# Two row buffers for each gathered block of U rows, and GpSimd's gathers ahead of its subtraction

### What does this kernel compute?

```python
q = (xt @ wq).reshape(t, 8, 2, 128)
sc = einsum('thcd,hcnd->thcn', q, keys)
v1, i1 = top_k(sc[:, :, 0], 16); v2, i2 = top_k(sc[:, :, 1], 16)
best, ci = top_k((v1[..., :, None] + v2[..., None, :]).reshape(t, 8, 256), 16)
e = i1[ci // 16] * 128 + i2[ci % 16]        # 128 experts for each token
g = softmax(best)
# for each block of 128 tokens
hid = einsum('td,tkd->tk', xx, u[e])
act = gelu(hid) * gg
out = einsum('tk,tkd->td', act, v[e])
```

### What was edited?

Each gathered block gets a second row buffer. Gather n goes to buffer n % 2, with a semaphore of its own, and waits for the dot of gather n - 2. GpSimd issues the two gathers of step j before the subtraction for step j + 1. The second buffer takes the place of the column tables, which move into the first 128 columns of each row of the `side_hi` and `side_lo` tiles; these columns belong to the gathered tokens and are read by no matmul here. Since V's high parts later overwrite those places, ScalarE waits for the last gate matmuls before it writes them. The second row buffer lies where two of the six accumulator tiles are loaded later, so those two loads now stand behind the stores of the last gates and one load of V, and wait for the last dots.

```diff
@@ -504,7 +503,7 @@
                 self.u_hi.append(sb(f"u_hi{n}", [P, C, P], R))
                 self.u_lo.append(sb(f"u_lo{n}", [P, C, P], R))
             self.row_hot = sb("row_hot", [P, 2, 8, NK])
-            self.col_gate = sb("col_gate", [P, 2, 8, NK])
+            self.found_odd = sb("found_odd", [P, GB, D])
             self.hid = sb("hid", [P, 2, TD])
             self.row_t = sb("row_t", [P, P])
             self.col_t = sb("col_t", [P, P])
...
@@ -898,7 +897,7 @@
                 score_item(n - 1)
 
 
-def hidden(nc, block, sem, m, x_hi, x_lo, x_first, iota, iota16, ident, uT_d, u_d, v_d, score_d, hid_d, gate_d,
+def hidden(nc, block, sem, m, x_hi, x_lo, x_first, iota, iota16, ident, side_hot, uT_d, u_d, v_d, score_d, hid_d, gate_d,
            pick_v, pick_act, blocks=TB):
 
 
...
@@ -928,7 +927,9 @@
     EARLY_Q = TD // STAGE - 1
     EARLY_T = EARLY_Q * STAGE
     u_raw, u_hi, u_lo = m.u_raw, m.u_hi, m.u_lo
-    hid, stage, row_hot, col_gate, score, found = m.hid, m.stage, m.row_hot, m.col_gate, m.score, m.found
+    hid, stage, row_hot, score = m.hid, m.stage, m.row_hot, m.score
+    found = (m.found, m.found_odd)
+    col_gate = [side_hot[1][:, :, 0:NK], side_hot[0][:, :, 0:NK]]
 
     cand = score.rearrange("p (h x) (y b) -> p h (x y) b", x=2, b=K)
     top, top_ix, top_ixf, pick_part, expert = m.top, m.top_ix, m.top_ixf, m.pick_part, m.expert
...
@@ -959,7 +960,7 @@
     turned = sem("turned")
     tables = sem("tables")
     kept = sem("kept")
-    found_in = [sem("found_in0"), sem("found_in1")]
+    found_in = [[sem("found_in0"), sem("found_odd_in0")], [sem("found_in1"), sem("found_odd_in1")]]
     dotted = m.dotted
     late_in = [sem("late_in0"), sem("late_in1")]
     late_dotted = m.late_dotted
...
@@ -1065,7 +1066,7 @@
             act.wait_ge(hot_ok, j - NO_GATES + 1)
             for i in range(TOK):
                 t = s * TOK + i
-                last = act.activation(col_gate[:, s % 2, i], col_gate[:, s % 2, i], ACT.Copy,
+                last = act.activation(col_gate[s % 2][:, i], col_gate[s % 2][:, i], ACT.Copy,
                                       scale=g_t[:, t:t + 1])
             last.then_inc(col_ok, 1)
 
...
@@ -1108,6 +1109,7 @@
                 if phase < GB:
                     continue
                 if last and s == SLOTS - 1:
+                    act.wait_ge(gate_mm, j - NO_GATES + 1)
                     high_first_v()
                 if phase > GB and s % PER == 0:
                     act.wait_ge(stage_out[s // PER], 16 * PARTS * (tb - GB))
...
@@ -1135,13 +1137,13 @@
 
         def gather(g, n):
 
-            if n:
-                pool.wait_ge(dotted[g], n)
-            else:
+            if n >= 2:
+                pool.wait_ge(dotted[g], n - 1)
+            elif n == 0:
                 pool.wait_ge(kept, g + 1)
-            pool.indirect_dma_start(found[:, g], None, u_d,
+            pool.indirect_dma_start(found[n % 2][:, g], None, u_d,
                                     bass.IndirectOffsetOnAxis(ap=pick_u[:, g, n:n + 1], axis=0))\
-                .then_inc(found_in[g], 16)
+                .then_inc(found_in[g][n % 2], 16)
 
         def gather_late(g, n):
             if n:
...
@@ -1157,11 +1159,11 @@
 
             for s in range(SLOTS):
                 j = tb * SLOTS + s
-                if not (last and s == SLOTS - 1):
-                    low_u(j + 1, s + 1)
                 for g in range(GB):
                     if LAG[g] <= j < LAG[g] + PICKS - LATE[g]:
                         gather(g, j - LAG[g])
+                if not (last and s == SLOTS - 1):
+                    low_u(j + 1, s + 1)
                 if last:
                     for g, n in late_picks(s):
                         gather_late(g, n)
...
@@ -1184,8 +1186,8 @@
             j = (tb - GB) * SLOTS + s
             if not (early and s < 2):
                 dve.wait_ge(gate_mm, j - 1)
-            for hot, picked in ((row_hot, row_t), (col_gate, col_t)):
-                last = dve.tensor_tensor(hot[:, s % 2],
+            for hot, picked in ((row_hot[:, s % 2], row_t), (col_gate[s % 2], col_t)):
+                last = dve.tensor_tensor(hot,
                                          iota[:, :].unsqueeze(1).to_broadcast([P, TOK, NK]),
                                          picked[:, s * TOK:(s + 1) * TOK].unsqueeze(2)
                                          .to_broadcast([P, TOK, NK]), ALU.is_equal)
...
@@ -1396,8 +1398,8 @@
 
         def dot(g, n):
 
-            dve.wait_ge(found_in[g], 16 * (n + 1))
-            dve.scalar_tensor_tensor(out=found[:, g], in0=found[:, g], scalar=1.0, in1=x_first[:, g],
+            dve.wait_ge(found_in[g][n % 2], 16 * (n // 2 + 1))
+            dve.scalar_tensor_tensor(out=found[n % 2][:, g], in0=found[n % 2][:, g], scalar=1.0, in1=x_first[:, g],
                                      op0=ALU.mult, op1=ALU.mult,
                                      accum_out=pick_act[:, g, bass.ds(n, 1)]).then_inc(dotted[g], 1)
 
...
@@ -1494,7 +1496,7 @@
                     pe.wait_ge(gate_ok, j - NO_GATES)
                 pe.wait_ge(col_ok, j - NO_GATES + 1)
                 for t in range(TOK):
-                    mm = pe.matmul(gate_ps[:, t], row_hot[:, s % 2, t], col_gate[:, s % 2, t],
+                    mm = pe.matmul(gate_ps[:, t], row_hot[:, s % 2, t], col_gate[s % 2][:, t],
                                    start=True, stop=True)
                 mm.then_inc(gate_mm, 1)
 
...
@@ -2058,14 +2060,22 @@
             cols = slice(n * NK // 4, (n + 1) * NK // 4)
             sp.dma_start(gate_d[TD // STAGE - 1, :, cols], m.stage[:, 1, cols]).then_inc(m.last_out[n > 0], 16)
 
-        for n in range(DENSE):
-            if n == 2:
+        def load_acc(n):
+            if n == BANKS:
                 sp.wait_ge(m.gate_mm, DENSE * 16)
+            elif n == 4:
+                for g in range(GB):
+                    sp.wait_ge(m.dotted[g], PICKS - m.late[g])
             sp.dma_start(acc[:, n], h_d[(GB + n) * P:(GB + n + 1) * P]).then_inc(acc_in[n >= BANKS], 16)
+
+        for n in range(4):
+            load_acc(n)
         sp.wait_ge(m.gate_ok, DENSE * 16)
         for n in range(4):
             store_last(n)
         load_v(1, 0)
+        for n in range(4, DENSE):
+            load_acc(n)
         for s in range(2):
             sp.wait_ge(m.hid_out[s], 16 * ALL_STEPS // 2)
         load_act(1, 1)
...
@@ -2350,6 +2360,8 @@
 
 
 
+            with ExitStack() as plain:
+                side_hot = [plain.enter_context(nc.sbuf_tensor(name, [P, C, T], F)) for name in ("hot_odd", "hot_even")]
             side_hi = sb("side_hi", [P, C, T], R)
             side_lo = sb("side_lo", [P, C, T], R)
             ident = sb("ident", [P, P])
...
@@ -2389,7 +2401,7 @@
             with nc.Block() as block:
                 route(nc, block, sem, m, side_hi, side_lo, x_first, ident, x, w_out, norm2_g, wq, keysT, h_d, uT,
                       score_d)
-                hidden(nc, block, sem, m, side_hi, side_lo, x_first, iota, iota[:, 0:K], ident, uT, u, v, score_d,
+                hidden(nc, block, sem, m, side_hi, side_lo, x_first, iota, iota[:, 0:K], ident, side_hot, uT, u, v, score_d,
                        hid_d, gate_d, pick_v, pick_act)
                 weigh(nc, block, sem, m, side_hi, side_lo, v, hid_d, gate_d, h_d, pick_v, pick_act, out)
 
```

More of the change, by code:

```diff
@@ L94, in project @@
         copied = sem("copied")
-        sq_ok = sem("qk_sq_ok")
         qss_ok = sem("qss_ok")
@@ L472 @@
     "out_ok", "acc_in0", "dotted1", "late_dotted1", "last_out1", "hid_out1", "a_in1", "first_lo_dve",
-    "stage_out1", "found_in1", "late_in1", "picked1", "acc_in1",
+    "stage_out1", "found_in1", "found_odd_in0", "found_odd_in1", "late_in1", "picked1", "acc_in1",
 )
```

### Where does the old version spend its time?

The page is one execution under the profiler, slowest core; times in us unless marked ns, Lnnn a source line. Parts: engine busy times, 40 slices in busy tenths (PEclk is TensorE's granted clock), DMA queues, the critical chain, the costliest instruction groups (busy, mean ns, idle before and its releaser), DMA issues.

```text
span 3282.7 us, 44092 instructions
## 1 busy us (share of the span) xinstructions
PE 3156.5 (96%) x17090; PEld 2853.3 (87%) x17090; DVE 2203.3 (67%) x3558; ACT 1221.4 (37%) x1899; POOL 1682.1 (51%) x843
## 2 busy tenths in 40 slices
PE   8999889899999999999999999998999999999997
PEld 6888778778899999999999999986888888888886
DVE  3513788444485777788888887764776667666665
ACT  4223567331122236555655665652222222121210
POOL 3420100112125565555555555746878787777773
PEclk9999999999999999999999999999999999999999
DMA  4364432321126776777766767997988787878784
GB/s 142 120 220 138 101 78 65 122 77 49 52 96 203 234 223 233 252 245 243 245 234 243 249 243 239 316 343 291 329 298 303 288 306 272 306 276 306 260 305 150
DMA packets 254403, 713.66 MB, mean 217 GB/s; under 512 B 21792, under 2 KB 79904, under 8 KB 247584
## 3 DMA queue, kind: packets, MB, share of 16 engines
q1 hardware_dynamic: 180512, 443.00, 39.6%
q0 software_dynamic: 73728, 268.47, 23.4%
HBM read 577.18 MB, written 134.22 MB: 217 GB/s over the span
## 4 chain that ended last, share of the span: by engine, by line
PE 58%; DMA 10%; DVE 7%; POOL 3%; issue 2%; ACT 1%; SPq 0%; DVEq 0%; POOLq 0%; ACTq 0%
PE banks L2294 27%; PE banks L1484 19%; DMA found<-in_u,pick_u 6%; PE banks L866 5%; PE banks L1497 3%; PE banks L845 2%; DVE found L1400 2%; DMA gate_in<-gate_d 2%; POOL u_lo L1133 1%; DVE col_gate L1188 1%; DMA v_raw<-in_v 1%; PE banks L874 1%; DVE row_hot L1188 1%; POOL found L1142 1%; DMA score<-in_u,pick_u 1%
## 5 line engine op out<-in xcount | busy, mean ns | idle before, releaser
L1400 DVE SCALAR_TENSOR_TENSOR found<-found,x_first 128x1024 f32<-128x1024 f32 x237 | 406.3, 1724 | 230.9 <-DMA found<-in_u,pick_u 229.9
L1133 POOL TENSOR_TENSOR u_lo<-u_raw,u_hi 128x1024 fp32r<-128x1024 f32 x127 | 357.5, 2815 | 357.4 <-ACT u_hi L1062 357.0
L1484 PE MATMUL banks<-side_hi,u_hi 128*128 128x384 f32 x2048 | 529.3, 339 | 0.0
L1484 PE MATMUL banks<-side_lo,u_hi 128*128 128x384 f32 x2048 | 521.1, 335 | 0.0
L1484 PE MATMUL banks<-side_hi,u_lo 128*128 128x384 f32 x2048 | 520.8, 335 | 0.0
L2294 PE MATMUL banks<-side_hi,act_hi 128*128 128x512 f32 x1488 | 459.9, 390 | 9.6 <-POOL act_lo L2174 7.3
L2294 PE MATMUL banks<-side_lo,act_hi 128*128 128x512 f32 x1488 | 459.2, 390 | 0.0
L2294 PE MATMUL banks<-side_hi,act_lo 128*128 128x512 f32 x1488 | 459.1, 390 | 0.0
L1142 POOL DMA_INDIRECT found<-in_u,pick_u x237 | 341.2, 1440 | 183.8 <-DVE found L1400 149.8
L2113 ACT ACTIVATE side_hi<-v_raw 128x2048 fp32r<-128x2048 f32 x62 | 119.0, 1919 | 783.6 <-DMA v_raw<-in_v 700.6
L2199 DVE TENSOR_TENSOR acc<-acc,banks 128x1024 f32<-128x1024 f32 x192 | 234.1, 1220 | 258.2 <-PE banks L2294 248.7
(11 more groups left out here) (241 smaller groups left out, 5415.3 us busy)
## 6 DMA issues: line engine op xcount, KB each, us to landing
u_raw<-in_uT SPq DMA_DIRECT2D x128, 512.0 KB, 3.5
v_raw<-in_v SPq DMA_DIRECT2D x63, 1024.0 KB, 10.4
hid_d<-hid SPq DMA_DIRECT2D x128, 384.0 KB, 5.1
gate_d<-stage SPq DMA_DIRECT2D x48, 1024.0 KB, 8.2
act_in<-hid_d SPq DMA_DIRECT2D x63, 768.0 KB, 8.3
gate_in<-gate_d SPq DMA_DIRECT2D x31, 1536.0 KB, 14.8
w_raw<-in_w_in SPq DMA_DIRECT2D x5, 2048.0 KB, 9.4
k_hi<-k_hi_d SPq DMA_DIRECT2D x32, 256.0 KB, 7.9
```

The source lines that it names most:

```text
L1133: pool.tensor_tensor(u_lo[s % 2][:, :, :], u_raw[:, :, :], u_hi[s % 2][:, :, :].bitcast(F), ALU.subtract).then_inc(u_lo_ok, 1)
L1400: dve.scalar_tensor_tensor(out=found[:, g], in0=found[:, g], scalar=1.0, in1=x_first[:, g], op0=ALU.mult, op1=ALU.mult, accum_out=pick_act ...
L1484: mm = pe.matmul(hid_ps[:, s % 2, half, 0:W], w[s % 2][:, ch], x[:, ch, GB * P + half * W:GB * P + (half + 1) * W], start=n == 0, stop=n = ...
```

### How long did it take before?

| what | value |
|---|---|
| median of 3 runs | 3286.35 us (3284.21 to 3294.93) |
| the profiled execution's own time | 3284.46 us |
| its span in the trace | 3282.7 us |
| PE busy | 3156.5 us (96%) |
| DVE busy | 2203.3 us (67%) |
| POOL busy | 1682.1 us (51%) |
| ACT busy | 1221.4 us (37%) |
| granted TensorE clock, mean | 0.985 |

### What happened to the run time?

Faster: a run takes 1.1% less time than it did.

With the change the kernel takes 3249.86 us (median of 4 runs, 3248.0 to 3250.92), against 3286.7 us before (4 runs, 3284.21 to 3294.93). The ratio is 0.9889 with a 95% interval of 0.9876 to 0.9903, a gain of 32 to 41 us. The profiled execution took 3249.3 us, with a span of 3247.5 us and a mean granted TensorE clock of 0.988 (before 0.985).

The account below looks back on a forecast made before the run. TensorE was taken to bound the kernel, waiting in gate steps for tables VectorE made late. Four groups 22 us, plus last group 3, minus 1 at the end, gave 24 us of 3286: 3262 us, range 3251 to 3278.

Parts of the forecast that it names:

- 22 us for four groups: In the gate steps, four groups of 16 were to give back 5.5 of the 6.6 us each loses.
- 3 us for the last group: The last group loses about 8 us; its late gathers keep one buffer, so only 3 us were counted as gained.
- a cost of 1 us at the end: At the end of the gate steps, ScalarE waits for the last gate matmuls, about 1 us more.
- The count: From the step at 1343.85 us to the last, 80 steps need 808.8 us; 843.3 passed, about 34 us lost.
- the moved accumulator loads cost nothing: Two accumulator loads moved behind the V load cost nothing, since VectorE waits for the gates until 2230.53 us anyway.
- the freed dot wait: In the gate steps, a gather no longer waits for the dot before it, removing VectorE's 156.1 us wait for rows.
- the earlier issue: In the gate steps, gathers are issued an estimated 8 us earlier, so rows lie ready when VectorE comes.
- The forecast's way to a slower kernel: GpSimd stands at a late dot before subtracting, TensorE waits 1 us in 80 steps: 3342 us; chance of slower 0.03.

### Why was the prediction wrong?

The kernel before took 3286.7 us; 3262 us was forecast, with a range of 3251 to 3278, and 3249.86 us was measured, a ratio of 0.9889 (0.9876 to 0.9903). The direction and the place were right; the gain, forecast at 24 us, was 36.8 us. The mechanism held in the main, and what failed is the size of its terms: 22 us for four groups, where 25.5 were measured, 3 us for the last group, where 6.5 were, and a cost of 1 us at the end that did not show.

**The main cause.** From step 32 of the 128 steps on, one for each slice of U and counted in groups of 16, VectorE builds the one-hot tables that TensorE's gate matmuls need. In the kernel before it stood at the dots until gathered rows had landed, so that its heavy ranking steps made the tables late. The rows were late because GpSimd issued each pair of gathers behind its subtraction, and the subtraction waits for a rounded U slice that comes at TensorE's pace. With the gathers moved ahead of the subtraction, and nothing else, the kernel took 3262.37 us, and the 64 steps from 48 to 112 took 648.2 us instead of 673.7, exactly as with the full change. With the second row buffers and the old order it took 3275.17 us, and those 64 steps 670.6 us. With both undone and the rest of the change kept, it took 3283.06 us, not to be told from the kernel before. VectorE's waits for these rows over the four groups (1360 to 2033 us) go with it: 91.1 us before, 31.0 with the order alone, 79.1 with the buffers alone, 23.0 with both.

**Where the lost time was.** The forecast counted steps: 80 of them at 10.11 us need 808.8 us, and 843.3 passed, so about 34 us were lost. The changed kernel gave 32.0 us of them back between steps 32 and 127 (994.94 us to 962.98). The count was right, and so was the choice to go by the distance of steps: from 1360 to 2033 us TensorE's busy time in the kernel before is 654.4 of 673 us, which shows only 18.6 us of waiting, while its groups there each took 6.4 us longer than in the changed kernel. The Trainium skill, Perfetto Trace Analysis, section Identifying the Most-Contended Engine, says that matmul busy time is a poor measure of how near a kernel is to its limit, because matmuls are pipelined. The trace agrees that it is a poor measure of the lost time here.

**The step that failed: what the groups would give back.** The forecast let four groups give back 5.5 of 6.6 us each, 22 us, because single steps with ranking and a slowed dot stay longer than 10.11 us. They gave 25.5 us, all but 0.3 us a group of what they had above the undisturbed pace. Such long steps are still there: in the changed kernel a table build beside the subtraction takes 3.42 us where one alone takes 1.22. But only a group's sum counts once VectorE may run ahead, and its busy time in the changed kernel was 144.0, 149.6 and 147.2 us in three groups of 162. It arrives at a group's end up to 11.2 us early. An added 0.68 us of VectorE work in each of the 96 steps cost nothing measurable (3250.79 us), partly because other VectorE operations then got shorter. The Trainium skill, SBUF — State Buffer, section Who interferes with whom, says that VectorE operations with two SBUF inputs and GpSimd operations that read SBUF lock each other out, and that the second blocks until the first is done. The trace is in line with it: a build of 1.22 us beside a subtraction of 2.40 us would take 3.62 us at most, and it took 3.42. One dot of the kernel before took 3.69 us, a little more than this sum.

**The last group.** The forecast gave it 3 of about 8 us, since its late gathers, 19 more into the score tile, keep one buffer. It gave 6.5 us. Two buffers alone gave 7.5 us there, and the order alone nothing. What bound this group before was in the main the ring of one-buffered early gathers (issue, landing, dot, next issue), 10.9 to 11.2 us a turn where a step takes 10.11. With the order alone another ring holds it at 159.2 us: the late gather stands behind the subtraction, this behind the early gathers, and they behind a dot that VectorE reaches only after the late row before; it took 22.4 us for two steps, where 20.2 are needed. The second buffer opens both. That the late gathers keep one buffer was given too much weight: they still make VectorE wait, 37.9 us in 15 waits, but the group is only 1.0 us longer than fifteen undisturbed steps.

**The cost at the end.** The forecast took off 1 us for ScalarE's wait for the last gate matmuls. The rounding of V does begin 1.0 us later after the last step, but from that step to the end it is 1087.02 us against 1087.09. That the moved accumulator loads cost nothing fits too. Both are only as sure as single executions are: the four experiments' kernels, with the same code in this stretch, took 1086.7 to 1089.9 us for it. Why neither shows is open; that VectorE waits for the gates anyway, as the forecast had it, was not tested by itself.

**The part of each half.** The forecast named the freed dot wait first and the earlier issue second. In the four groups it is the reverse: freeing the dot wait alone took that wait from 75.0 us to 0.6 and won 3.1 us. What the second buffer adds to the order is 12.5 us by the medians (3262.37 and 3249.86). In the steps 10.1 us of it show: 6.6 in the last group and 3.5 before step 48. My own theory in the experiments, that neither half works without the other, fell too.

**The other side.** The forecast's way to a slower kernel was GpSimd standing at a late dot in front of the subtraction. With the full change TensorE waits for no low part in any step. With the order alone this path is real but small: GpSimd stood up to 8.9 us at a dot, TensorE waited 4.3 us in 7 waits for the low part, the longest 1.4 us, and the steps up to 48 took 3.5 us more. In the four groups GpSimd stood at dots for 211.7 us and TensorE did not wait, since GpSimd was idle nearly as long before (269.5 us, now 276.3 in all). The priced 1 us in each of 80 steps is far off in either case.

By the sum, 32.0 us replace the forecast's 24, and 3286.7 - 32.0 is 3254.7, inside the range. So the mis-sized terms alone do not carry the time out of the range. The measured median lies 4.8 us lower still, 1.1 us below the range. Of this, 3.2 us show in the profiled executions ahead of the stage, where five executions of the changed layout spread nearly as far (930.8 to 933.5 us). The remaining 1.6 us are that the medians differ by 36.8 us and the profiled executions by 35.2. The kernel with both parts undone had a ratio of 0.9986 to 1.0006, so up to 4.6 us from the moved tiles and waits are not excluded either. What these 4.8 us are stays open.

### What carries over to other kernels?

In an engine's program, put what needs only a free buffer ahead of what must wait for the bottleneck engine. A second buffer behind such a wait frees little, and the order of two instructions won 25 us here where the buffers won 10. To judge whether a helper engine will keep up once its waits are gone, add up its work over the whole period in which it may run ahead, not step by step. A ring of issue, landing, use and next issue needs a second buffer only where one turn is longer than its share of steps. Follow such rings through every engine that works in order: with the order changed and one buffer, the subtraction and the late gathers stood in the ring too.

### What did the runs show of the hardware?

The time from issue to landing of the same 128x1024 gather is not one number: in the kernel before the median was 6.4 us with two gathers a step and 8.5 us in the last group with three or four. I had priced it once for all groups. The count of gathers alone does not set it, as the early gathers of the last group had a median of 6.1 us with the order alone and of 6.9 and 7.0 us in the changed kernel; what does stays open. The added reduction, with one SBUF input and its output in PSUM, took 662 to 695 ns in all 96 cases, and 31 of them ran beside a subtraction of GpSimd, while dots, with two SBUF inputs, went from 1.21 up to 3.43 us in the changed kernel.
